# Prior-token products of the state-space branch: sixteen tiles in five visits over four PSUM banks instead of eleven visits over two

### What is the reference?

```python
z = x @ w_in + b_in
fq, fk, fv, ff, su, cq, ck, cv, g_fox, g_ssm, g_ca = split(z)
# su: 512 channels in 32 groups of 16; each group drives 64 complex states
xr, xi = einsum('bsgc,gpc->bsgp', ug, bbr), einsum('bsgc,gpc->bsgp', ug, bbi)
h[t] = a * h[t-1] + x[t]            # complex, diagonal, over all tokens
y = Re(C h) + D * u
```

### What does the change do?

Tiles are visited as 4, 3, 3, 3 and 3, behind blocks 24, 25, 27, 29 and 31. Before, they were visited behind each of the blocks 23 to 33, as 2, 2, 2, 2, 1, 1, 1, 1, 1, 2 and 1. Tile t goes to bank 4 + t % 4 in place of 4 + t % 2, on PE and on DVE, and PE waits for the tile four before it. Matmuls, operands and DVE's work on a tile stay the same.

```diff
 G_AFTER = {}
-for _t, _b in enumerate([1, 1, 2, 2, 3, 3] + [4, 4, 5, 6, 7, 8, 9, 10, 10, 11]):
+for _t, _b in enumerate([2, 2, 2, 2, 3, 3, 3, 5, 5, 5, 7, 7, 7, 9, 9, 9]):
     G_AFTER.setdefault(FIRST[SLOT0["fk"] + 1] + _b, []).append(_t)
...
             pe.wait_ge(tj_copied, TABLE_GROUPS)
-            if t >= 2:
-                pe.wait_ge(g_used, t - 1)
+            if t >= 4:
+                pe.wait_ge(g_used, t - 3)
...
-                    mm = pe.matmul(bank(4 + t % 2)[64 * g:64 * g + 64, c * 16 * NPB:(c + 1) * 16 * NPB],
+                    mm = pe.matmul(bank(4 + t % 4)[64 * g:64 * g + 64, c * 16 * NPB:(c + 1) * 16 * NPB],
...
-            g = bank(4 + t % 2)[:, 0:32 * NPB].rearrange("p (n c) -> p n c", c=16)
+            g = bank(4 + t % 4)[:, 0:32 * NPB].rearrange("p (n c) -> p n c", c=16)
```

### What did one profiled run look like?

The page is one execution under the profiler, slowest core; times in us unless marked ns, Lnnn a source line. Parts: engine busy times, 40 slices in busy tenths (PEclk is TensorE's granted clock), DMA queues, the critical chain, the costliest instruction groups (busy, mean ns, idle before and its releaser), DMA issues.

```text
span 597.9 us, 11825 instructions; the slowest of 8 cores (594.7 to 597.9 us)
## 1 busy us (share of the span) xinstructions
PE 581.5 (97%) x4907; PEld 549.4 (92%) x4907; DVE 332.1 (56%) x907; ACT 207.7 (35%) x423; POOL 91.9 (15%) x159
## 2 busy tenths in 40 slices
PE   6999999999999999999999999999999999999994
PEld 6989988799999999987889999999999999999994
DVE  3779993364888872023651725533613177445894
ACT  3728303221222211234552545141424153114670
POOL 3400000000045663502312440000101000000000
PEclk8999999999999999999999999999999999999998
DMA  8704203010012325599997864999774999999201
GB/s 231 242 7 139 74 1 140 1 71 1 2 71 72 107 76 146 144 292 327 289 337 251 271 206 152 314 329 341 266 254 157 280 335 331 295 306 293 77 1 36
DMA packets 19610, 108.56 MB, mean 182 GB/s; under 512 B 3346, under 2 KB 4914, under 8 KB 8420
## 3 DMA queue, kind: packets, MB, share of 16 engines
q1 hardware_dynamic: 15408, 97.01, 49.3%
q0 software_dynamic: 3568, 10.73, 6.6%
q10 hardware_dynamic: 580, 0.06, 0.1%
HBM read 107.23 MB, written 0.56 MB: 180 GB/s over the span
## 4 chain that ended last, share of the span: by engine, by line
PE 84%; DVE 6%; POOL 5%; issue 2%; DMA 1%; ACT 1%; DVEq 0%; SPq 0%; POOLq 0%
PE PS L521 31%; PE PS L601 12%; PE PS L1697 8%; PE PS L609 8%; PE PS L1210 5%; PE PS L560 4%; PE PS L538 2%; PE PS L822 2%; PE PS L836 2%; DVE YG L726 2%; PE PS L643 1%; DMA RAW<-in_w_slots 1%; PE PS L884 1%; PE PS L584 1%; POOL HHX L770 1%
## 5 line engine op out<-in xcount | busy, mean ns | idle before, releaser
L601 PE MATMUL PS<-WH,XH 128*128 128x256 f32 x280 | 80.0, 286 | 0.0
L521 PE MATMUL PS<-XF,RAW 128*128 128x130 f32 (+1 forms) x704 | 79.0, 275 | 0.0
L521 PEld LDWEIGHTS PS<-XF,RAW 128*128 128x128 f32 x704 | 78.9, 191 | 0.0
L601 PE MATMUL PS<-WL,XH 128*128 128x256 f32 x280 | 78.5, 280 | 0.0
L601 PE MATMUL PS<-WH,XL 128*128 128x256 f32 x280 | 78.5, 280 | 0.0
L521 PE MATMUL PS<-XRES,RAW 128*128 128x130 f32 x512 | 60.0, 276 | 0.0
L521 PEld LDWEIGHTS PS<-XRES,RAW 128*128 128x128 f32 x512 | 58.3, 190 | 1.2 <-issue 1.0
L601 PEld LDWEIGHTS PS<-WH,XH 128*128 128x128 f32 x280 | 52.7, 188 | 2.0 <-ACT VC L622 0.2
L601 PEld LDWEIGHTS PS<-WL,XH 128*128 128x128 f32 x280 | 52.8, 188 | 0.0
L601 PEld LDWEIGHTS PS<-WH,XL 128*128 128x128 f32 x280 | 52.7, 188 | 0.0
L609 PE MATMUL PS<-XH,WH 128*128 128x512 f32 (+1 forms) x128 | 46.7, 365 | 0.0
(11 more groups left out here) (385 smaller groups left out, 1228.4 us busy)
## 6 DMA issues: line engine op xcount, KB each, us to landing
RAW<-in_w_slots SPq DMA_DIRECT2D x87, 1024.0 KB, 7.7
XRAW<-in_xT SPq DMA_DIRECT2D x8, 513.0 KB, 8.6
MB<-cum_scratch POOLq DMA_DIRECT2D x8, 512.0 KB, 16.4
MB<-in_rel POOLq DMA_DIRECT2D x8, 320.0 KB, 9.2
RAW<-in_w_slots SPq DMA_DIRECT2D x8, 128.0 KB, 11.6
MRAW<-in_memT POOLq DMA_DIRECT2D x1, 1024.0 KB, 17.9
XRES<-in_x_own POOLq DMA_DIRECT2D x1, 520.0 KB, 9.6
GROW<-in_g_row POOLq DMA_DIRECT2D x1, 512.0 KB, 11.0
```

Source lines behind the costliest of these rows:

```text
L521: mm = pe.matmul(dst[:, f, t], w[:, c0:c0 + P], x[:, k, t], start=(k == 0), stop=(k == nk - 1))
L601: mm = pe.matmul(dst[:, 0:256], x_[:, k, p0:p0 + P], w_(q)[:, w], start=(k == 0 and x_ is xh and w_ is wh), stop=(k == KD - 1 and x_ is xl ...
```

### How fast was the old version?

| | |
|---|---|
| median of 3 runs | 600.62 us (599.16 to 600.88) |
| the profiled execution | 599.76 us |
| its span (slowest core, first to last instruction) | 597.9 us |
| spans of the 8 cores | 594.7 to 597.9 us |
| granted TensorE clock of the cores | 0.990 to 0.996 |
| PE busy / DVE / ACT / POOL | 97% / 56% / 35% / 15% of the span |

### Faster or slower?

New time over old: 0.9955, so close to no change.

| | before | after |
|---|---|---|
| median | 600.24 us, 6 runs | 597.74 us, 6 runs |
| ratio after to before | | 0.9955, 95% interval 0.9937 to 0.9973 |
| profiled execution | 599.76 us | 597.88 us |
| span, slowest core | 597.9 us (core 0) | 596.0 us (core 4) |

A forecast was written before the change was run, and what follows sets the result against it. PE's instruction stream, busy 97% of the span, was taken as the bound. Six fixed visit parts (2.1 us) and the wait on table copies (0.9) gave 3.0 us off 600.62, so 597.6 us; range 596.4 to 599.5.

The forecast's parts named there:

- What bounds the kernel: Whole kernel: PE is busy 97% of the span, so time taken off its instruction stream should come off the end.
- Price of a visit: PE's prior-token visits: 0.35 us fixed and 0.39 a tile; six fixed parts fewer save 2.1 us.
- Both bounds: Third and fourth tile of a visit: 0.56 us each leaves 2.0 us of visit savings, 0.19 us each makes 4.2 gained.
- The wait: PE at the first prior-token product: 0.88 us waiting for ACT's table copies goes once block 24 stands between.
- DVE's margins: Visits and scan start: DVE frees banks 3.1 us or more ahead, and the start state is ready 6.9 us ahead.
- The time: Whole kernel: 3.0 us less, median 597.6 us, profiled execution 596.8 us.
- The reading of the rule: Passes alternating between column halves: 49 ns each, taken as one behind the other, against the rule of parallel tiles.
- The bound of 4.2 us: Visits of three and four tiles: gain if the output halves ran at once there, 0.19 us a further tile.
- the rival's chance of 0.05: Long visits: the rival that column halves overlap there, 4.2 us gained, 596.4 us; chance 0.05.
- The rival of a late DVE: Long visits: DVE falls behind and PE waits, 4.5 us lost in all, 602.1 us; chance 0.04.
- The rival with the largest chance: In or behind the scan: all 3.0 us given back, 600.6 us, or half, 599.1; chance 0.15 including only one term paying.

The follow-up runs named there:

- five-visit kernel: Against the kernel before: four banks and five visits, the first still behind block 23; 65.75 us from first transposes to scan input against 67.90, ratio 0.9955.
- full-width: Against the kernel before: same order and banks, each prior-token matmul takes 128 table columns in place of 64; ratio 1.0086.
- same-half: Against the kernel before: same order of visits, both 64-column matmuls of a pair use the lower half of the columns; ratio 1.0097.
- dense kernel: Against the kernel before: four visits of four tiles behind four blocks in a row, 24 to 27; ratio 1.0052.

### Why the forecast held, and where it did not

- **What bounds the kernel.** Right. PE's order sets the time from the transposes to the end, and every edit of it arrived there.
- **Price of a visit, 0.35 us and 0.39 a tile.** Right, and the third and fourth tile cost what the second did. After, the visit of four is 119.54 - 112.06 - 5.59 = 1.89 (forecast 1.91), that of three 126.68 - 119.54 - 5.64 = 1.50 (1.52). Both bounds were wide of it.
- **The wait, 0.88 us.** Right: 0.89 between the five-visit kernel and the change.
- **DVE's margins.** Right. DVE takes 1.51 us a tile in long visits too. Tile 2 is done near 117.1 (third tile begun at 115.66), tile 6 is written near 120.3: 3.2 us, forecast 3.1. The start state ends at 155.47 ahead of the scan at 162.22, 6.75 us, forecast 6.9:

```profile
155.24 0.23 DVE L1933 TENSOR_SCALAR UOWN<-UOWN,DC 128x8 f32<-128x8 f32 x1
155.38 2.35 DVE L446 TENSOR_TENSOR WL<-RAW,WH 128x1024 fp32r<-128x1024 f32 x2
162.89 0.29 DVE L708 TENSOR_TENSOR T<-PS,VT 128x130 f32<-128x130 f32 x1 [5.16 <-PE PS L680]
```

  DVE's idle time ahead of the scan grew from 1.8 to 5.2 us.
- **The time.** 597.6 forecast, 597.74 measured. The size in the stretch was 3.04 for 3.0. That the whole time met the forecast to 0.14 us is in part luck: the forecast took 3.0 from 600.62, the median before of the new runs is 600.24, and the interval of the ratio leaves 1.6 to 3.8 us for the gain. The profiled execution was to be 596.8 and was 597.88, because of the 1.06 us ahead of the stretch on its slowest core, for which the forecast had no term; L680 is at 162.22 in place of 161.2 for the same reason.
- **The reading of the rule was wrong.** The prediction set "TensorEngine Tiling (Array Packing)", Tiling Modes (Key Properties), of the Trainium skill, that different tiles of the array work in parallel, against the 49 ns a pass and said that the trace disagrees. It does agree: the halves already ran side by side, since the same pass costs 96 ns in one half alone and passes start in pairs 6 or 7 ns apart. The bound of 4.2 us built on a further halving, and the rival's chance of 0.05, had nothing behind them. The mistake was to read the mean distance of 49 ns as one pass behind another, without the start times of single passes.
- **What the fixed part is** had been left open. By the full-width and the same-half kernels it is the change between the full array and half of its columns. The same section of the Trainium skill says that changing the tiling mode drains the engine; by that rule, the traces agree, with 0.35 us for going in and out at half width and 0.01 where the visit keeps the full width.
- **The rival of a late DVE was underpriced.** It was put at 4.5 us for a DVE that is slow, with no term for the clock. In the dense kernel the waits were as its expectation had them, 4.2 us, and on seven cores of eight the clock added some 1.5.
- **The rival with the largest chance, a gain given back in or behind the scan (0.15), is ruled out** by two distances that are the same before and after, 65.5 us in the scan and 433.7 and 433.8 us from its first input to the end.

### What carries over to other kernels?

Where small matmuls of another array shape are strewn between large ones, the number of visits costs, not only the work in them: take the price from distances between starts, with one and two units in a visit, and see how many units the free banks allow in one. Visits must be spaced so that the consumer keeps up, as a wait inside costs its own length and can cost a slower clock behind it. And a step moved behind one more block gains the wait that it had, as long as the consumer isn't made late by it.

### What did the runs show of the hardware?

- Two 128x64 stationaries in alternating column halves: 49 ns a pass of 112 columns, two starting together every 96 ns; both in one half 96 ns a pass, a 128x128 stationary 111 ns (float32, two passes a matmul, clock 1.00).
- Going from full-width to half-width matmuls and back costs about 0.35 us together, whether behind it are blocks of 512 or of 256 columns.
- Three gaps of 0.90 us, one in each 1.51 us, were followed by 2.7 us at a granted clock of 0.50 on core 5, and by a slower clock on seven of the eight cores; on core 0, with the same gaps, it stayed at 1.00. The single gap of 0.84 us in the kernel before was not followed by a slower clock: by the stretches of that trace the clock was 1.00 from 96 to 107 us and from 107 to 120.
